# A two-block transformer kernel: output projection's items in another order, and a mixer's projections with weights split two items ahead

**Trace summary.** How to read it: one execution, slowest core, us unless ns; L and a number is a source line. 1 busy time by engine, 2 the same in 40 slices (tenths; PEclk the granted TensorE clock), 3 DMA queues, 4 the chain that set the end, 5 groups by cost and what they waited for, 6 DMA issues and landing times.

```text
span 2625.4 us, 37956 instructions
## 1 busy us (share of the span) xinstructions
PE 2482.9 (95%) x15190; PEld 2011.2 (77%) x15190; DVE 1392.4 (53%) x2043; ACT 1031.0 (39%) x1402; POOL 191.9 (7%) x136
## 2 busy tenths in 40 slices
PE   8999999998999999989999999988997999999993
PEld 6888888776788887877768888777675888888882
DVE  5433445565443344566453323356655666666666
ACT  4222234335322222346442212233543555556652
POOL 1000010000100002200130000220002000000000
PEclk9999999999999999999999999999998999999997
DMA  4222222101222221230112322223113677777773
GB/s 151 104 104 80 108 96 100 73 25 41 104 104 104 81 108 68 92 113 33 65 64 96 112 80 104 88 79 110 49 39 155 235 267 267 266 279 283 268 267 138
DMA packets 50751, 328.36 MB, mean 125 GB/s; under 512 B 5856, under 2 KB 5984, under 8 KB 19168
## 3 DMA queue, kind: packets, MB, share of 16 engines
q1 hardware_dynamic: 45184, 310.60, 32.1%
q0 software_dynamic: 4032, 13.88, 1.5%
q10 hardware_dynamic: 1440, 2.57, 0.3%
HBM read 317.58 MB, written 9.44 MB: 125 GB/s over the span
## 4 chain that ended last, share of the span: by engine, by line
PE 82%; DVE 8%; ACT 3%; DMA 3%; issue 2%; POOL 0%; DVEq 0%; ACTq 0%; POOLq 0%; SPq 0%
PE ps L2309 16%; PE ps L2310 16%; PE ps L2311 16%; PE ps L919 5%; PE ps L1529 2%; PE ps L1513 2%; PE ps L1530 2%; PE ps L1531 2%; DMA expert_rows<-y_tail,sidx 2%; PE ps L1568 2%; PE ps L422 1%; PE ps L1555 1%; PE ps L1569 1%; PE ps L1570 1%; PE ps L974 1%
## 5 line engine op out<-in xcount | busy, mean ns | idle before, releaser
L2309 PE MATMUL ps<-xh,wh 128*128 128x512 f32 x1280 | 506.1, 395 | 39.0 <-DVE xl L2165 14.0
L2310 PE MATMUL ps<-xl,wh 128*128 128x512 f32 x1280 | 503.5, 393 | 0.0
L2311 PE MATMUL ps<-xh,wl 128*128 128x512 f32 x1280 | 503.2, 393 | 0.0
L1900 DVE TENSOR_TENSOR wl<-raw,wh 128x2048 fp32r<-128x2048 f32 (+3 forms) x137 | 331.0, 2416 | 144.5 <-ACT wh L1895 144.5
L1895 ACT CAST wh<-raw 128x2048 fp32r<-128x2048 f32 (+3 forms) x137 | 270.2, 1972 | 318.8 <-PE ps L2311 284.5
L1756 DVE TENSOR_TENSOR wml<-raw_m,wmh 128x2048 fp32r<-128x2048 f32 (+1 forms) x146 | 307.2, 2114 | 162.1 <-ACT wmh L1615 160.7
L1615 ACT CAST wmh<-raw_m 128x2048 fp32r<-128x2048 f32 (+1 forms) x146 | 258.7, 1773 | 187.8 <-PE ps L1513 114.5
L2309 PEld LDWEIGHTS ps<-xh,wh 128*128 128x128 f32 x1280 | 243.9, 191 | 96.8 <-issue 22.6
L2310 PEld LDWEIGHTS ps<-xl,wh 128*128 128x128 f32 x1280 | 243.8, 190 | 51.1 <-issue 0.5
L2311 PEld LDWEIGHTS ps<-xh,wl 128*128 128x128 f32 x1280 | 243.6, 190 | 51.1
L2309 PE MATMUL ps<-ah,wh 128*128 128x512 f32 x528 | 206.2, 391 | 0.0
(11 more groups left out here) (385 smaller groups left out, 4006.5 us busy)
## 6 DMA issues: line engine op xcount, KB each, us to landing
raw_m<-in_moe SPq DMA_DIRECT2D x104, 1024.0 KB, 5.1
raw<-in_ffn_up SPq DMA_DIRECT2D x65, 1024.0 KB, 4.8
raw_m<-in_moe SPq DMA_DIRECT2D x32, 768.0 KB, 4.6
raw<-in_in SPq DMA_DIRECT2D x20, 1024.0 KB, 4.8
raw<-in_ffn_down SPq DMA_DIRECT2D x12, 1536.0 KB, 6.6
raw<-in_ffn_down SPq DMA_DIRECT2D x12, 1280.0 KB, 5.3
raw<-in_cmp SPq DMA_DIRECT2D x8, 1024.0 KB, 4.8
raw<-in_out SPq DMA_DIRECT2D x8, 1024.0 KB, 4.8
```

The costliest lines, as they stand in the source:

```text
L1900: nc.vector.tensor_tensor(wl[:, slot, 0:size], raw[:, slot, 0:size], wh[:, slot, 0:size].bitcast(F32), ALU.subtract).then_inc(lo_ready, 1)
L2309: nc.tensor.matmul(dst, hi_w, hi_x, start=(k == 0), stop=False)
L2310: nc.tensor.matmul(dst, hi_w, lo_x, start=False, stop=False)
L2311: return nc.tensor.matmul(dst, lo_w, hi_x, start=False, stop=(k == last_k))
```

**Timings so far.**

| what | value |
|---|---|
| median of 3 runs (lowest to highest) | 2628.9 us (2626.28 to 2630.57) |
| the profiled execution: its time, its span | 2627.23 us, 2625.4 us |
| PE busy | 2482.9 us (95% of the span) |
| DVE, ACT, POOL busy | 1392.4, 1031.0, 191.9 us |
| chain that ended last | PE 82%, DVE 8%, ACT 3%, DMA 3% |
| mean granted TensorE clock | 0.981 of full speed |
| longest PE waits, `ps L2309 <- DVE xl L2165` / `<- wl L1900` / `<- xl L2141`; `ps L542 <- wl L1900` | 14.0 us in 3 / 7.9 in 4 / 5.3 in 1; 3.8 in 1 |
| ACT, in this stretch: cast of a weight item of 1024 columns, of 2048 | 1.03, 1.90 us |
| ACT: squares of two chunks; high part of one chunk | 1.15; about 0.62 us |
| DVE: `wl` of 1024 columns, of 2048; add to two chunks of `xT`; `xl` of one chunk | 1.22 to 1.68, 2.3 to 2.6; 1.22; about 0.75 us |
| one step of PE at full clock (128x512 matmul, start to start) | 0.227 us |
| `outa` items: end of item 0 and item 1 on PE | 648.3 and 649.6 us of the span |

**Task.**

```python
# first block, end
x = x + mixed @ w_out[layer]                      # 1024 -> 1024; the change acts on its attention half
x = x + 0.5 * _swiglu(_rms_norm(x, ffn2_norm[layer]), ffn2_w1[layer], ffn2_w3[layer], ffn2_w2[layer])
# second block, start and each layer
h = layer_norm(x, ln_in_g, ln_in_b)
for l in range(DEPTH_2):
    z = h @ w_in[l]                               # q, kc, vc, ks, vs, kw, vw, gates, u, bg, cg
    ...
    kc_c = compress(kv(kc), ...)                  # kc and vc are spread over windows first
    vc_c = compress(kv(vc), ...)
    ...
    h = layer_norm(ALPHA * h + m, ln1_g[l], ln1_b[l])
```

**Patch.** The column blocks of `outa` are stored in the order 2, 3, 0, 1, so that its items make chunks 4, 5, then 6, 7, then 0 to 3. During the items the programs split weights two items ahead and make `xh` and `xl` of chunks 4 to 7; the first item of `ffn2` takes its chunks in that order. In `in1` and `in2` weights are split two items ahead as well, one split of VectorE going between the two window passes of item 0, and items 2 and 3 get banks of their own.

```diff
+        LATE_FIRST = (4, 5, 6, 7, 0, 1, 2, 3)
+        def in_bank(l, j):
+            return 4 * ((first[f"in{l}"] + j) % 2) + 2 * (j // 2)
@@ act_mixer: items in1 / in2 on ScalarE
-                ahead(act_split, n, n % 2, n // 2, ITEM, j, 4)
+                if j == 0:
+                    ahead(act_split, n, n % 2, n // 2, ITEM, j, 4)
+                if j < 3:
+                    act_split(n + 2, n % 2, (n + 2) // 2, sizes[n + 2])
...
-                    nc.scalar.copy(flat(dst), flat(ps[:, 4 * (n % 2):4 * (n % 2) + 2])).then_inc(q_hi, 1)
+                    nc.scalar.copy(flat(dst), flat(ps[:, in_bank(l + 1, j):in_bank(l + 1, j) + 2])).then_inc(q_hi, 1)
@@ dve_mixer: the same items on VectorE
-                ahead(dve_split, n, n % 2, n // 2, ITEM, j, 4)
+                if j == 0:
+                    ahead(dve_split, n, n % 2, n // 2, ITEM, j, 4)
+                else:
+                    if j < 3:
+                        dve_split(n + 2, n % 2, (n + 2) // 2, sizes[n + 2])
...
                         ins.then_inc(d_window, 1)
+                        if kv == 0:
+                            dve_split(n + 2, n % 2, (n + 2) // 2, sizes[n + 2])
@@ rms_square and rms_lo get an index i for the place in the order, beside the chunk c
@@ ScalarE, items outa
-                if j:
-                    act_split(n + 1, (n + 1) % 2, (n + 1) // 2, sizes[n + 1])
+                if j < 3:
+                    act_split(n + 2, n % 2, (n + 2) // 2, sizes[n + 2])
+                pair = LATE_FIRST[2 * j:2 * j + 2]
+                if j == 3:
+                    act.wait_ge(item_done, n + 1)
+                    for c in LATE_FIRST[4:6]:
+                        rms_hi("ffn2", c)
                 act.wait_ge(evac_done, n + 1)
-                for c in (2 * j, 2 * j + 1):
-                    rms_square("ffn2", c)
-            for c in range(KD):
-                rms_hi("ffn2", c)
+                if j == 3:
+                    for c in pair:
+                        rms_hi("ffn2", c)
+                for i, c in enumerate(pair):
+                    rms_square("ffn2", c, 2 * j + i)
+                if j < 2:
+                    for c in pair:
+                        rms_hi("ffn2", c)
@@ VectorE, items outa
-                if j:
-                    dve_split(n + 1, (n + 1) % 2, (n + 1) // 2, sizes[n + 1])
-                add_to_x(n, n % 2, j, 1.0, 1.0)
-            for c in range(KD):
-                rms_lo("ffn2", c)
+                if j < 3:
+                    dve_split(n + 2, n % 2, (n + 2) // 2, sizes[n + 2])
+                add_to_x(n, n % 2, (j + 2) % 4, 1.0, 1.0)
+                if j < 2:
+                    for i in (2 * j, 2 * j + 1):
+                        rms_lo("ffn2", LATE_FIRST[i], i)
+            for i in range(4, KD):
+                rms_lo("ffn2", LATE_FIRST[i], i)
@@ TensorE
+            def in_columns(l, norm):
+                for j in range(4):
+                    n = first[f"in{l}"] + j
+                    slot, bank = n % 2, in_bank(l, j)
+                    pe.wait_ge(lo_ready, n + 1)
+                    if j < 2:
+                        pe.wait_ge(evac_done, n - 1)
+                    units = [(k, m) for k in range(KD) for m in range(2)] if j == 0 else [(k, m) for m in range(2) for k in range(KD)]
+                    for k, m in units:
+                        if j == 0:
+                            pe.wait_ge(x_lo, split_base[norm] + k + 1)
+                        tile = slice((m * KD + k) * TILE, (m * KD + k + 1) * TILE)
+                        mm = split_product(ps[:, bank + m], wh[:, slot, tile], wl[:, slot, tile], xh[:, k], xl[:, k], k, KD - 1)
+                    mm.then_inc(item_done, 1)
...
+                            order=LATE_FIRST if name == "ffn2" and part == 0 else None,
...
-            columns("in1", 4, KD, xh, xl, x_lo, split_base["ln_in"])
+            in_columns(1, "ln_in")
-            columns("in2", 4, KD, xh, xl, x_lo, split_base["ln2_0"])
+            in_columns(2, "ln2_0")
@@ layout of the weights
-    t["outa"] = column_layout(i["w_out"][0][:512])
+    t["outa"] = column_layout(i["w_out"][0][:512])[[2, 3, 0, 1]]
```

More of the change, by code:

```diff
@@ L1148, in dve_mixer @@
                         for g in range(2):
-                            src = ps[g * HD:(g + 1) * HD, 4 * (n % 2) + kv].rearrange("p (m c r) -> p c m r", c=8, r=2)
+                            src = ps[g * HD:(g + 1) * HD, in_bank(l + 1, 0) + kv].rearrange("p (m c r) -> p c m r", c=8, r=2)
                             for par in range(2):
@@ L1166, in dve_mixer @@
                     dve.wait_ge(q_hi, 3 * l + j)
-                    nc.vector.tensor_tensor(flat(lo), flat(ps[:, 4 * (n % 2):4 * (n % 2) + 2]), flat(hi).bitcast(F32),
+                    nc.vector.tensor_tensor(flat(lo), flat(ps[:, in_bank(l + 1, j):in_bank(l + 1, j) + 2]), flat(hi).bitcast(F32),
                                             ALU.subtract).then_inc(evac_done, 1)
@@ L1998, in rms_hi, with rms_square @@
                 nc.scalar.activation(xh[:, c], xT[:, c], ACT.Copy, scale=vec(RMS_GAIN[name])[:, c:c + 1]).then_inc(x_hi, 1)
[L2000 to L2004, removed]
+            def rms_square(name, c, i=None):
+                at, i = 8 * RMS[name], c if i is None else i
+                if i >= 4:
+                    act.wait_ge(r_sum, at + i - 3)
                 elif at:
                     act.wait_ge(r_sum, at)
-                nc.scalar.activation(sq[:, c % 4], xT[:, c], ACT.Square).then_inc(r_sq, 1)
+                nc.scalar.activation(sq[:, i % 4], xT[:, c], ACT.Square).then_inc(r_sq, 1)
             def rms_rstd(name):
@@ L2136, in _, with rms_lo @@
             chain = Chain(dve, dve_chain)
-            def rms_lo(name, c):
-                dve.wait_ge(x_hi, split_base[name] + c + 1)
+            def rms_lo(name, c, i=None):
+                dve.wait_ge(x_hi, split_base[name] + (c if i is None else i) + 1)
                 nc.vector.scalar_tensor_tensor(xl[:, c], xT[:, c], vec(RMS_GAIN[name])[:, c:c + 1], xh[:, c].bitcast(F32),
```

**Outcome.** The kernel now needs 0.56% less time.

The changed kernel takes 2614.48 us (median of 4 runs, 2610.47 to 2615.77) against 2629.56 us before (four runs, of which three gave the median that the forecast starts from): ratio 0.9944, 95% interval 0.9932 to 0.9956. That is 14.7 us less (11.6 to 17.9), or 15.1 us by the medians.

What follows compares the result with a forecast made beforehand. TensorE was taken to set the end, losing time to waits for splits and half clock behind the longer ones. 9.0 us at the output projection and 7.9 us in the mixers sum to 16.9 us less: 2612 us, range 2608 to 2618.

Steps and rivals of the forecast that it cites:

- The mixers: In `in1` and `in2`: waits of 2.83 and 3.60 us go, with 1.5 us of half clock behind the latter; 7.9 us less.
- The output projection: From `outa` to `ffn2`: of 13.6 us of waits and half clock, about 4.6 us stay and 9.0 us go.
- That half clock would not follow the shortened waits: At `outa` and `ffn2`: the 9.0 us go only if no half clock follows; otherwise about 3 us come back.
- a wait of about 1.4 us: Third `outa` item: its split starts at the end of item 0, leaving about 1.4 us in place of 3.79.
- 0.5 us for the fourth: Fourth `outa` item: the first pair's squares, high and low parts stand ahead of its split, about 0.5 us of wait.
- 2.7 us for the feed-forward stage: First `ffn2` item: the second pair's work stands ahead of its split, `wl` ready near 665.1, about 2.7 us of wait.

**Why the prediction was right in time, and where a step of it missed.**

The main cause of the measured 15.1 us: TensorE waits less for work that ScalarE and VectorE had put off, and no longer runs at half clock behind these waits. The waits for the third item's weights in the two mixers (2.83 and 3.60 us) are gone; those at the output projection and the feed-forward stage behind it fell from 9.10 to 4.84 us. Between the last matmul of the second output-projection item and the second item of the next feed-forward stage the kernel takes 27.62 us in place of 36.01; the first projection of the second block's two mixers takes 45.96 and 45.79 us in place of 49.51 and 51.68. The stages between them last as long as before to within 0.01 us, so a gain in one goes through to the end. With either part of the change alone the kernel gained 7.4 us (mixers) and 6.6 us (output projection); with both, 14.7 us by the ratio of the runs. The forecast was 16.9 us less, 2612 us; 2614.48 were measured, inside its range.

- The mixers: forecast 7.9 us, that the third item's split ahead of the second window pass takes the whole wait away, and the half clock behind the longer one. The traces show 3.5 and 5.9 us, 9.4 together: the waits of 2.83 and 3.60 us are gone, the item behind the longer one takes 10.88 in place of 12.62 us, and most of the rest is the first item of each mixer, 0.4 us shorter, which the forecast did not count. The mechanism was right.
- The output projection: forecast 9.0 us, measured 8.4. That half clock would not follow the shortened waits was a condition of the forecast. It held in the changed kernel's trace (granted clock 1.00 behind both the 2.27 and the 1.99 us), in part by luck: with the splits ahead alone, a wait of 2.28 us at the same place was followed by half clock.
- The step that missed is the composition of what stays there: "a wait of about 1.4 us" for the third item, 0.5 us for the fourth, 2.7 us for the feed-forward stage. The waits were 2.27, 0.58 and 1.99 us; the sum, 4.84 against 4.6 us, came out by errors that cancel. The forecast took the weights' low part for the last thing to arrive. By the new program order the addition to `xT`, which frees the PSUM banks that the item two further on writes, stands behind the split on VectorE, and TensorE started 1.2 us after the low part each time, as that addition ended. With banks of their own for the two later items all three waits ended with the low part of the weights.
- The forecast also counted the three waits as if each were a loss of its own. They are one chain: from the end of the first item, ScalarE and VectorE work in turn for 16.26 us until the feed-forward weights are ready. Banks of their own for the two later items took 1.2 us off the end of it and nothing else: the stretch came to 26.46 in place of 27.62 us.
- Left out of the sum: half clock at places the change does not touch. The unchanged wait of 2.24 us ahead of the output projection was followed by half clock in four of the six traces (the kernel before, the changed one and four variants), the changed kernel's among them, and not in the other two; it cost 1.5 to 2.7 us there. From the stage behind the second mixer's first projection to the end the changed kernel's trace lost 3.7 us. The variants' traces show 1.0 us at most there, and 2.4 of the 3.7 us belong to a wait of 2.10 us with half clock behind it near 2175 us that no other trace has, so the change is not shown to cause the loss. Why the clock falls at one execution and not at another was not isolated. The Trainium skill (TensorE: Matmul & The Clock Gate, Part 1) says that the window in which the hardware watches the engine's activity runs freely and does not start anew with a kernel, so that the point of transition varies; these traces agree in so far as one and the same wait had both outcomes.

**What to carry to other kernels.**

When weights are prepared further ahead, look at what each engine's program then puts behind that work: an evacuation behind a split holds PSUM banks, and the tensor engine waits for it instead. Several short waits in a row can be one chain of two other engines; add up that chain first, since shortening one of the waits gains only what it takes off the chain (banks of their own took 1.2 us off one wait and 1.2 us off the whole stretch, though three starts had waited for an addition). And where the stages between two changes are bound by the tensor engine and last as long as before, as here to within 0.01 us, gains in separate places add.

**What the runs showed of the hardware that had not been expected.**

The same wait did not have the same clock behind it. A wait of 3.79 us for the third output item was followed by half clock before, and by full clock with only the mixers' part changed; waits of 2.24 and 2.28 us had either. In the changed kernel's second mixer half clock set in without any listed wait, in or right behind a run of 64-column matmuls at full busy share (the first column behind the window is its length, the second PE's busy time; the third number from the end is the granted clock):

```profile
1792.40:1795.80 3.40, 3.40 (x63) 3.38 (x62) 0.69 (x1) 0.00 (x0) 0.00 (x0) 1.00 0.67 275
1795.80:1799.20 3.40, 3.40 (x19) 2.90 (x18) 2.68 (x7) 0.00 (x0) 0.00 (x0) 0.51 0.00 0
```

With only the output projection's part changed the same place stayed at full clock:

```profile
1805.10:1808.50 3.40, 3.40 (x31) 2.91 (x30) 2.57 (x7) 0.00 (x0) 0.00 (x0) 1.00 0.00 0
```

The six traces hold twelve passes of a mixer. All twelve run at half clock behind the wait of 4.68 us at their start; after that, in each of them, the granted clock fell to half at exactly one of two places within the next 110 us: behind the wait of the third item of the first projection (the second mixer of the kernel before, and both mixers with only the output projection's part changed), or some 70 us later behind these small matmuls (the other nine, the first mixer of the kernel before among them, at 1144.9 us). So taking away the wait in the second mixer did not take this second spell of half clock out of it but moved it, in all four traces with the mixers' part, to where it costs less. Behind the wait the item had taken 1.74 us longer. At the later place TensorE gets most of the loss back at its next waits: the changed kernel's lead over the kernel before is 16.3 us ahead of the spell, 13.2 us at its end and 15.9 us again by 1810 us, and in the other three traces the lead is back to within 0.5 us as well. Why the clock falls at one of the two places or the other is not shown.
